# Expert weights laid out pair by pair: both experts' rows side by side on each partition

## The chip, the cores and the metric

The kernel runs on one core of a Trainium2 chip. The core has five engines that run side by side and wait for one another through semaphores: PE (TensorE, the matmuls), DVE (VectorE), ACT (ScalarE), POOL (GpSimd) and SP (SyncE, which here only issues DMAs). The 16 DMA engines of the core move data between HBM and the on-chip memory SBUF. The metric is device time in microseconds (us) of one execution, lower is better; before the change the median of three runs is 1330.92 us (1328.62 to 1336.5).

## The reference

Two layers of a hybrid encoder over 512 tokens of width 1024. Each layer is an attention block (windowed attention with sinks and a mixture of dilated attentions, gated, with a residual), then a mixture of experts. The change touches the mixture alone:

```python
glog = (t @ w_rg) + b_rg                       # top-1 of 4 groups
elog = take_group((t @ w_re) + b_re, argmax(glog))
top_v, top_i = lax.top_k(elog, 2)              # top-2 of the 8 experts of that group
combine = sum(one_hot(eid, 32) * top_w)
a = einsum('cd,edf->cef', t, w_g)              # w_g, w_u: 32 experts, 1024 x 256 each
u = einsum('cd,edf->cef', t, w_u)
z = silu(a) * u * combine
y = einsum('cef,efd->cd', z, w_d)              # w_d: 32 experts, 256 x 1024 each
```

All of it is computed in float32. Every expert's weights (2 MB for gate and up, 1 MB for down) must be read once in each layer, 96 MB a layer.

## The kernel before, in words

Each layer has an attention part (a stream of 512 KB weight tiles through `raw`, matmuls at lines 538 to 540) and an expert part. The expert part takes the 32 experts as 16 pairs (`PAIRS`), one expert on the upper and one on the lower 64 rows (`CAP`) of PE. One pair is, in order on PE: the gate and up matmuls (`up_step`, line 837, 16 for each expert), the transposes of the next pair's token rows (`turn`, line 832), the transposes of `z` (line 848), a small product that finds the rows of the pair three further on (`read_info`, line 826), and the down matmuls (`down_step`, line 853).

Weights arrive in a ring of three slots (`RING = 3`). A slot has `gu` (gate and up, 32 KB a partition) and `dn` (down, 16 KB a partition). SP issues the loads of pair p once pair p - 3 has left the slot: `load_gu` (line 388) waits for `gu_ok`, `load_dn` (line 393) for `dn_ok`. Pairs 0 and 1 are loaded ahead in 4 KB pieces (`load_piece`) during the attention part. The pairs in `PARTS` (2, 3, 14 and 15 in four parts, 13 in two) are loaded in parts with a semaphore for each (`load_gu_part`, line 398, and `load_dn_part`, line 403), so that PE can start on the first part. All of SP's loads go through one DMA queue, q1 in the profile.

POOL has a DMA queue of its own, q0. In each pair it issues a gather of token rows of 4 KB (`xg<-h_rows`, line 1742), for the pair three further on, and straight behind it a scatter of results (`y_rows<-yb`, line 1747), for the pair before. Of the 128 rows of a pair only those with a token carry data.

Results leave PE's banks through two buffers, `yb[n % 2]`: ACT copies one half (line 1186), DVE the other (line 1567). Both first wait for the scatter of pair n - 2, which reads the same buffer. Behind that copy DVE has, in its program order, `sel` for a later pair (line 1544) and then `z` of the next pair (line 1626), which that pair's down matmuls need; ACT has `sil` of the next pair (line 1190). PE's down matmuls of the next pair also wait for both copies, since they reuse banks 4 and 5.

```python
for n in range(PAIRS):                         # DVE, from line 1620 on, cut
    choose((n + 1) % 2, 2 * (n + 3), sel_ok)   # sel
    dve.wait_ge(sil_ok, n0 + n + 1)
    tt(z[:, :], bank[n % 2][:, FE:2 * FE], sil[:, :], ALU.mult).then_inc(z_ok, 1)
    ...
    y_half(n)                                  # waits dn_ok and ysc[n % 2], then yb
```

`m_hi` and `m_lo` hold the merged attention result, split in two terms, and lie where slot 2 of the ring is filled later: a part of pair 2 may be loaded when the output projection is done with one tile of 128 tokens.

Of the kernel before, what the change touches and what calls it, by code (L numbers as in the profile page):

```python
# [6 lines left out]
FP32 = mybir.dt.float32  # L7
F32R = mybir.dt.float32r
# [7 lines left out]
P = 128  # L16
T = 512
TT = T // P
D = 1024
KD = D // P  # L20
# [3 lines left out]
NE = 32  # L24
NGRP = 4
EPG = NE // NGRP
FE = 256
CAP = 64
PAIRS = NE // 2
# [3 lines left out]
RING = 3  # L33
# [97 lines left out]
def hybrid_encoder(nc, x_in, stream, gu_w, dn_w, params, g_rows, consts, masks, out):  # L131
    L = stream.shape[0]
# [4 lines left out]
    def at(name, offset, shape, dt):  # L137
        return nc.alloc_sbuf_tensor_at(name, [P, *shape], dt, offset=offset)
# [4 lines left out]
    KB = 1024  # L143
    base = after(nc.sbuf_base)
    R_X, R_C, R_W, R_H, R_Q, R_S = (base + n * KB for n in (0, 16, 31, 79, 135, 183))
    x = at("x", R_X, [TT, D], FP32)
    cst = at("cst", R_C, [C_END], FP32)
    o = R_C + 4 * C_END
# [15 lines left out]
    wts = small[:, 256:288].rearrange("p (t n) -> p t n", n=8)  # L164
    assert o <= R_C + 15 * KB - 64, o

    gu = [at(f"gu{i}", r, [2, KD, 2 * FE], FP32) for i, r in enumerate((R_W, R_H, R_Q))]
    dn = [at(f"dn{i}", r + 32 * KB, [2, 2, D], FP32) for i, r in enumerate((R_W, R_H, R_Q))]
    h_hi = at("h_hi", R_H, [KD, T], F32R)
    h_lo = at("h_lo", R_H + 16 * KB, [KD, T], F32R)  # L170
# [11 lines left out]
    pj = at("pj", R_W + 30 * KB, [2, T], FP32)  # L182
    prob = [at(f"prob{i}", a, [2, MB], FP32) for i, a in enumerate((R_Q + 30 * KB, R_Q + 36 * KB, R_W + 34 * KB))]
    pt = [at(f"pt{i}", a, [2, MB], FP32) for i, a in enumerate((R_Q + 42 * KB, R_W + 40 * KB))]
    m_hi = at("m_hi", R_Q, [TT, KD, P], F32R)
    m_lo = at("m_lo", R_Q + 16 * KB, [TT, KD, P], F32R)
    sg = at("sg", R_Q + 32 * KB, [2, 2, T], FP32)
    mab = at("mab", R_Q + 40 * KB, [2, 2, T], FP32)
    xn = at("xn", R_Q, [TT, D], FP32)
# [15 lines left out]
    xgt = at("xgt", R_H + 48 * KB, [2, KD, P], FP32)  # L205
# [58 lines left out]
    with ctx:  # L264
        bank = [ctx.enter_context(nc.psum_tensor(f"bank{i}", [P, T], FP32)) for i in range(8)]
# [41 lines left out]
        gu_ld, dn_ld = sems(*(f"gu_ld{i}" for i in range(RING))), sems(*(f"dn_ld{i}" for i in range(RING)))  # L307
        gu_part = {p: sems(*(f"gu_part{p}_{q}" for q in range(n))) for p, n in PARTS.items()}
        dn_part = {p: sems(*(f"dn_part{p}_{f}" for f in range(2))) for p in PARTS}
# [62 lines left out]
        def _(sp):  # L372
# [12 lines left out]

            def load_gu(l, p):
                s = p % RING
                sp.dma_start(gu[s][:, :, :, :].rearrange("p e k n -> p e (k n)"),
                             gu_w[bass.ds(l * PAIRS + p, 1), :, :, :].rearrange("o e p n -> p (o e) n")).then_inc(gu_ld[s], 16)

            def load_dn(l, p):
                s = p % RING
                sp.dma_start(dn[s][:, :, :, :].rearrange("p e k n -> p e (k n)"),
                             dn_w[bass.ds(l * PAIRS + p, 1), :, :, :].rearrange("o e p n -> p (o e) n")).then_inc(dn_ld[s], 16)

            def load_gu_part(l, p, q):
                w = KD // PARTS[p]
                sp.dma_start(gu[p % RING][:, :, q * w:(q + 1) * w, :].rearrange("p e k n -> p e (k n)"),  # L398
                             gu_w[bass.ds(l * PAIRS + p, 1), :, :, q * w * 2 * FE:(q + 1) * w * 2 * FE].rearrange(
                                 "o e p n -> p (o e) n")).then_inc(gu_part[p][q], 16)  # L400

            def load_dn_part(l, p, f):
                sp.dma_start(dn[p % RING][:, :, f, :],  # L403
                             dn_w[bass.ds(l * PAIRS + p, 1), :, :, f * D:(f + 1) * D].rearrange("o e p n -> p (o e) n")).then_inc(dn_part[p][f], 16)

            def load_piece(l, p, n):

                if n < 8:
                    e, k = divmod(n, 4)
                    dst, src = gu[p][:, e, 2 * k:2 * k + 2, :].rearrange("p k n -> p (k n)"), gu_w[bass.ds(l * PAIRS + p, 1), e, :, k * D:(k + 1) * D]  # L410
                    done = first_gu[p]
                else:
                    e, f = divmod(n - 8, 2)
                    dst, src = dn[p][:, e, f, :], dn_w[bass.ds(l * PAIRS + p, 1), e, :, f * D:(f + 1) * D]
                    done = first_dn[p]
                sp.dma_start(dst, src.rearrange("o p n -> p (o n)")).then_inc(done, 16)

# [11 lines left out]
            for l in range(L):  # L429
# [55 lines left out]
                def more_experts(r, p, q):  # L485
                    sp.wait_ge(dn_ok, (l + 1) * PAIRS)
                    need(sp, ov_sc, q * 16)
                    sp.dma_start(gu[0][:, :, :, :].rearrange("p e k n -> p e (k n)"),
                                 gu_w[bass.ds(l * PAIRS + p, 1), :, :, :].rearrange("o e p n -> p (o e) n")).then_inc(ov_ld, 16)
                    sp.dma_start(dn[0][:, :, :, :].rearrange("p e k n -> p e (k n)"),  # L490
                                 dn_w[bass.ds(l * PAIRS + p, 1), :, :, :].rearrange("o e p n -> p (o e) n")).then_inc(ov_ld, 16)

                overflow(sp, l, more_experts)

# [37 lines left out]
        def _(pe):  # L532
            mm = nc.tensor.matmul
# [24 lines left out]
            for l in range(L):  # L558
# [190 lines left out]
                for kp in range(4):  # L749
# [3 lines left out]
                    for t in range(TT):  # L753
                        last = out_step(0, kp, t)
# [79 lines left out]

                def up_step(b, x_s, w_s, k):
                    for e in range(2):
                        last = mm(bank[b][e * CAP:(e + 1) * CAP, :], xgt[:, x_s, k, e * CAP:(e + 1) * CAP], gu[w_s][:, e, k, :],  # L837
                                  start=k == 0, stop=k == KD - 1)
                    return last

# [10 lines left out]
                def down_step(w_s, half, f):  # L851
                    for e in range(2):
                        last = mm(bank[4 + half][e * CAP:(e + 1) * CAP, :], zt[:, f, e * CAP:(e + 1) * CAP],  # L853
                                  dn[w_s][:, e, f, half * T:(half + 1) * T], start=f == 0, stop=f == 1)
                    return last

                def down(w_s, done):
# [945 lines left out]
def lay_out(np, w):  # L1803

    w_in, L = w["w_in"], w["w_in"].shape[0]
    stream = np.zeros((L, NT, P, KD, P), np.float32)

    def tile(cols):
        return w_in[:, :, cols].reshape(L, KD, P, len(cols)).transpose(0, 2, 1, 3)

    ar = np.arange
    a_q = [np.concatenate([j * DH + ar(DH), (j + 4) * DH + ar(DH)]) for j in range(4)]
    for i, (b, kind, idx) in enumerate(QKV):
        if b == 0:
            cols = 640 + ar(P) if kind == V else 512 + ar(P) if idx == 4 else a_q[idx]
        else:
            pair = (b - 1) * P
            if kind == V:
                cols = 768 + idx * 768 + 512 + pair + ar(P)
            else:  # L1820
                cols = 768 + (idx // 2) * 768 + (idx % 2) * 256 + pair + ar(P)
        stream[:, i] = tile(cols)
    rows_a = np.concatenate(a_q)
    wa = w["w_branch_a"][:, rows_a, :].reshape(L, 4, P, D)
    wb = w["w_branch_b"].reshape(L, 2, P, D)
    for m in range(KD):
        i = NQ + 3 * m
        cols = m * P + ar(P)
        stream[:, i] = tile(3072 + cols)
        stream[:, i + 1] = tile(4096 + cols)  # L1830
        stream[:, i + 2, :, 0:4] = wa[..., cols].transpose(0, 2, 1, 3)
        stream[:, i + 2, :, 4:6] = wb[..., cols].transpose(0, 2, 1, 3)
    stream = stream.reshape(L, NT, P, D)
    wo = w["w_out"].reshape(L, 4, 2, P, 2, T)
    for dh in range(2):
        for kp in range(4):
            stream[:, NQ + NGATE + 4 * dh + kp] = wo[:, kp, :, :, dh].transpose(0, 2, 1, 3).reshape(L, P, D)

    across = [EPG * (n % NGRP) + n // NGRP for n in range(NE)]

    def up(a):
        return a[:, across].reshape(L, NE, KD, P, FE).transpose(0, 1, 3, 2, 4)

    gu_w = np.concatenate([up(w["w_exp_gate"]), up(w["w_exp_up"])], axis=-1).reshape(L * PAIRS, 2, P, KD * 2 * FE)
    dn_w = w["w_exp_down"][:, across].reshape(L, NE, 2, P, D).transpose(0, 1, 3, 2, 4).reshape(L * PAIRS, 2, P, 2 * D)
    router = np.concatenate([w["w_router_expert"][..., across], w["w_router_group"]], axis=-1)
    router = router.reshape(L, KD, P, NLOG).transpose(0, 2, 1, 3).reshape(L, P, KD * NLOG)
    bias = np.concatenate([w["b_router_expert"][..., across], w["b_router_group"]], axis=-1)
    bias = np.broadcast_to(bias[:, None, :], (L, P, NLOG))
    g_col = w["attn_norm_g"].reshape(L, KD, P).transpose(0, 2, 1)  # L1850
    order = [h for j in range(4) for h in (j, j + 4)]
    sink = np.broadcast_to(w["a_sink"][:, None, order], (L, P, 8))
    g2_col = w["ffn_norm_g"].reshape(L, KD, P).transpose(0, 2, 1)
    params = np.concatenate([router, bias, g_col, g2_col, sink], axis=-1)
    g_rows = np.broadcast_to(w["final_norm_g"][None, :], (P, D))
    return [np.ascontiguousarray(a) for a in (w["x"].reshape(T, D), stream, gu_w, dn_w, params, g_rows)]
# [16 lines left out]
```

## Time and profile before

| what | value |
|---|---|
| median of three runs | 1330.92 us (1328.62 to 1336.5) |
| time of the profiled execution | 1330.62 us |
| its span, first to last instruction | 1328.8 us |
| PE busy | 1203.0 us, 91% |
| DMA queue q1 (SP) | 58624 packets, 282.45 MB, 56.5% of 16 engines |
| DMA queue q0 (POOL) | 10592 packets, 21.71 MB, 4.4% |
| expert part of layer 0, first gate and up matmul to last result | 421.97 to 645.69 us |
| expert part of layer 1 | 1077.58 to 1303.14 us |

The profiled execution took 1.8 us more than its span, and 0.3 us less than the median. Shares are means over parts with different limits: in the attention part PE is busy and the DMA engines are mostly idle, in the expert part both are busy. The profile's packets are the units into which a transfer is cut for a DMA engine; a contiguous run on one partition gives one.

### The profile page before, as it was taken

How to read it: one execution, taken by the hardware profiler on the slowest of the kernel's cores; microseconds unless marked ns; L12 is line 12 of the kernel's file. 1: busy time of each engine (PE TensorE's matmuls, PEld its weight loads, DVE VectorE, ACT ScalarE, POOL GpSimd, SP SyncE). 2: the span in 40 equal slices, each digit the busy share in tenths (PEclk: the TensorE clock that was granted, in tenths of full speed). 3: DMA queues.
4: the chain of work that ended last, by engine and by line, in shares of the span. 5: the costliest groups of instructions: out<-in, count | busy, mean ns of one | idle time of the engine just before them, and what ended most of it. 6: DMA issues, size and time to landing. Idle time of an engine off the chain costs nothing.

```text
span 1328.8 us, 17378 instructions
## 1 busy us (share of the span) xinstructions
PE 1203.0 (91%) x6332; PEld 789.3 (59%) x6332; DVE 559.9 (42%) x1391; ACT 408.0 (31%) x828; POOL 237.2 (18%) x179
## 2 busy tenths in 40 slices
PE   6999998999989999888599999899998999988971
PEld 5777777888875343333177777778887844433320
DVE  4557765423345232221445677552333342322115
ACT  5334456333242110001334444563333411110002
POOL 0324420222201111111011434002221011111100
PEclk9999999999999999899899999999999989999996
DMA  5433311553656999999723342136437579999995
GB/s 193 119 94 105 96 56 34 206 189 95 254 187 226 421 425 423 424 420 412 309 84 87 93 118 73 33 112 220 133 107 285 175 271 416 424 423 423 419 412 215
DMA packets 69439, 305.97 MB, mean 230 GB/s; under 512 B 11968, under 2 KB 12224, under 8 KB 59120
## 3 DMA queue, kind: packets, MB, share of 16 engines
q1 hardware_dynamic: 58624, 282.45, 56.5%
q0 software_dynamic: 10592, 21.71, 4.4%
q8 instruction: 48, 0.79, 0.3%
q10 hardware_dynamic: 144, 0.77, 0.2%
q14 instruction: 31, 0.25, 0.1%
HBM read 289.68 MB, written 23.07 MB: 235 GB/s over the span
## 4 chain that ended last, share of the span: by engine, by line
PE 66%; DMA 15%; DVE 6%; SPq 5%; ACT 4%; issue 3%; DVEq 1%; POOLq 0%; ACTq 0%
PE bank L538 13%; PE bank L540 13%; PE bank L539 13%; DMA gu<-in_gu_w 12%; PE bank L837 10%; PE bank L853 4%; SPq L398 3%; DMA raw<-in_stream 2%; PE bank L647 2%; PE bank L676 2%; SPq L403 2%; PE bank L611 1%; PE bank L832 1%; PE bank L780 1%; ACT prob L1055 1%
## 5 line engine op out<-in xcount | busy, mean ns | idle before, releaser
L837 PE MATMUL bank<-gu,xgt 128*64 128x512 f32 x1024 | 240.4, 620 | 37.6 <-DMA gu<-in_gu_w 35.4
L538 PE MATMUL bank<-h_hi,w_hi 128*128 128x512 f32 x640 | 253.7, 396 | 4.3 <-DVE h_lo L1287 3.4
L540 PE MATMUL bank<-h_hi,w_lo 128*128 128x512 f32 x640 | 250.1, 391 | 0.0
L539 PE MATMUL bank<-h_lo,w_hi 128*128 128x512 f32 x640 | 249.9, 391 | 0.0
L1233 DVE TENSOR_TENSOR w_lo<-raw,w_hi 128x1024 fp32r<-128x1024 f32 x102 | 130.2, 1277 | 171.6 <-ACT w_hi L965 171.6
L837 PEld LDWEIGHTS bank<-gu,xgt 128*64 128x64 f32 x1024 | 75.2, 142 | 198.7 <-issue 151.3
L538 PEld LDWEIGHTS bank<-h_hi,w_hi 128*128 128x128 f32 x640 | 120.6, 189 | 29.5 <-issue 5.3
L540 PEld LDWEIGHTS bank<-h_hi,w_lo 128*128 128x128 f32 x640 | 120.6, 188 | 25.7
L539 PEld LDWEIGHTS bank<-h_lo,w_hi 128*128 128x128 f32 x640 | 120.6, 188 | 23.8
L965 ACT ACTIVATE w_hi<-raw 128x1024 fp32r<-128x1024 f32 x102 | 107.4, 1053 | 59.7 <-PE bank L540 56.2
L853 PE MATMUL bank<-dn,zt 128*64 128x512 f32 x512 | 116.9, 599 | 6.3 <-ACT zt L1192 2.8
L1626 DVE TENSOR_TENSOR z<-bank,sil 128x256 f32<-128x256 f32 x32 | 13.6, 424 | 229.2 <-ACT sil L1190 229.2
L1190 ACT ACTIVATE sil<-bank 128x256 f32<-128x256 f32 x32 | 12.3, 384 | 260.7 <-PE bank L837 260.7
L1742 POOL DMA_INDIRECT xg<-h_rows,slot x32 | 32.4, 1012 | 323.3 <-DVE slot L1554 302.5
L1712 POOL TENSOR_TENSOR swp<-swp,cst 128x512 f32<-128x512 f32 x34 | 46.7, 1374 | 234.0 <-DMA swp<-pj 234.0
L1727 POOL TENSOR_TENSOR mab<-mab 128x512 f32<-128x512 f32 x16 | 35.2, 2200 | 277.8 <-DVE mab L1432 277.8
L853 PEld LDWEIGHTS bank<-dn,zt 128*64 128x64 f32 x512 | 33.9, 136 | 64.8 <-issue 53.1
L1567 DVE COPY yb<-bank 128x512 f32<-128x512 f32 x32 | 22.1, 691 | 114.0 <-PE bank L853 72.7
L1301 DVE TENSOR_TENSOR rca<-pj,cst 128x512 f32<-128x512 f32 x34 | 37.5, 1102 | 60.2 <-ACT pj L1039 60.2
L1186 ACT ACTIVATE yb<-bank 128x512 f32<-128x512 f32 x32 | 19.1, 598 | 134.6 <-PE bank L853 86.4
L538 PE MATMUL bank<-w_hi,m_hi 128*128 128x512 f32 x128 | 52.3, 408 | 7.1 <-DVE w_lo L1258 7.1
L540 PE MATMUL bank<-w_hi,m_lo 128*128 128x512 f32 x128 | 50.9, 398 | 0.0
(187 smaller groups left out, 1600.1 us busy)
## 6 DMA issues: line engine op xcount, KB each, us to landing
gu<-in_gu_w SPq DMA_DIRECT2D x18, 4096.0 KB, 31.9
raw<-in_stream SPq DMA_DIRECT2D x112, 512.0 KB, 3.6
dn<-in_dn_w SPq DMA_DIRECT2D x18, 2048.0 KB, 32.6
gu<-in_gu_w SPq DMA_DIRECT2D x32, 1024.0 KB, 14.8
dn<-in_dn_w SPq DMA_DIRECT2D x20, 1024.0 KB, 19.1
gu<-in_gu_w SPq DMA_DIRECT2D x32, 512.0 KB, 5.1
swp<-pj SPq DMA_DIRECT2D x136, 64.0 KB, 2.2
dn<-in_dn_w SPq DMA_DIRECT2D x16, 512.0 KB, 5.5
```

The costliest lines, as they stand in the source:

```text
L398: sp.dma_start(gu[p % RING][:, :, q * w:(q + 1) * w, :].rearrange("p e k n -> p e (k n)"), gu_w[bass.ds(l * PAIRS + p, 1), :, :, q * w * 2 ...
L538: mm(dst, ah, bh, start=start, stop=False)
L539: mm(dst, ah, bl, start=False, stop=False)
L540: return mm(dst, al, bh, start=False, stop=stop)
L837: last = mm(bank[b][e * CAP:(e + 1) * CAP, :], xgt[:, x_s, k, e * CAP:(e + 1) * CAP], gu[w_s][:, e, k, :], start=k == 0, stop=k == KD - 1)
L853: last = mm(bank[4 + half][e * CAP:(e + 1) * CAP, :], zt[:, f, e * CAP:(e + 1) * CAP], dn[w_s][:, e, f, half * T:(half + 1) * T], start=f ...
L965: run(w_hi[i % 2][:, :], raw[:, i % 2, :], ACT.Copy).then_inc(hi_ok, 1)
L1233: tt(w_lo[i % 2][:, :], raw[:, i % 2, :], w_hi[i % 2][:, :].bitcast(FP32), ALU.subtract).then_inc(lo_ok, 1)
L1301: tt(rca[:, r % 2, :], pj[:, r % 2, :], c(C_COS, T), ALU.mult).then_inc(pj_dve, 1)
L1712: g.tensor_tensor(swp[:, r % 2, :], swp[:, r % 2, :], c(C_SIN, T), ALU.mult).then_inc(sn_ok, 1)
L1727: g.tensor_tensor(mab[:, half, 0, :], mab[:, half, 0, :], mab[:, half, 1, :], ALU.add).then_inc(sum_ok, 1)
L1742: pool.indirect_dma_start(out=xg[n % 2][:, :], out_offset=None, in_=h2_rows[:, :], in_offset=bass.IndirectOffsetOnAxis(ap=slot[:, n, 1:2]. ...
```

## The change

The two experts of a pair were two blocks in HBM, each with its 128 rows; now the pair is one block of 128 rows, and row p holds the weights of both experts for partition p, for each of the eight steps k one expert's 2 KB beside the other's. The tiles in SBUF get the same order: `gu` is `[KD, 2, 2 * FE]` in place of `[2, KD, 2 * FE]`, `dn` is `[f, e, D]` in place of `[e, f, D]`. So a load of `gu` is one run of 32 KB a partition, where it was two of 16 KB; `dn` is one of 16 KB, where it was two of 8 KB; a quarter of `gu` one of 8 KB, where it was two of 4 KB; a half of `dn` the same. The pieces of pairs 0 and 1 stay at 4 KB. `m_hi` and `m_lo` are interleaved by tile of tokens, so that a quarter of slot 2 still covers one tile's place. No instruction is added, removed or moved.

```diff
-    gu = [at(f"gu{i}", r, [2, KD, 2 * FE], FP32) for i, r in enumerate((R_W, R_H, R_Q))]
+    gu = [at(f"gu{i}", r, [KD, 2, 2 * FE], FP32) for i, r in enumerate((R_W, R_H, R_Q))]
...
-    m_hi = at("m_hi", R_Q, [TT, KD, P], F32R)
-    m_lo = at("m_lo", R_Q + 16 * KB, [TT, KD, P], F32R)
+    m_both = at("m_both", R_Q, [TT, 2, KD, P], F32R)
+    m_hi, m_lo = m_both[:, :, 0, :, :], m_both[:, :, 1, :, :]
...
             def load_gu(l, p):
                 s = p % RING
-                sp.dma_start(gu[s][:, :, :, :].rearrange("p e k n -> p e (k n)"),
-                             gu_w[bass.ds(l * PAIRS + p, 1), :, :, :].rearrange("o e p n -> p (o e) n")).then_inc(gu_ld[s], 16)
+                sp.dma_start(gu[s][:, :, :, :].rearrange("p k e n -> p (k e n)"),
+                             gu_w[bass.ds(l * PAIRS + p, 1), :, :].rearrange("o p n -> p (o n)")).then_inc(gu_ld[s], 16)
...
             def load_gu_part(l, p, q):
                 w = KD // PARTS[p]
-                sp.dma_start(gu[p % RING][:, :, q * w:(q + 1) * w, :].rearrange("p e k n -> p e (k n)"),
-                             gu_w[bass.ds(l * PAIRS + p, 1), :, :, q * w * 2 * FE:(q + 1) * w * 2 * FE].rearrange(
-                                 "o e p n -> p (o e) n")).then_inc(gu_part[p][q], 16)
+                sp.dma_start(gu[p % RING][:, q * w:(q + 1) * w, :, :].rearrange("p k e n -> p (k e n)"),
+                             gu_w[bass.ds(l * PAIRS + p, 1), :, q * w * 4 * FE:(q + 1) * w * 4 * FE].rearrange(
+                                 "o p n -> p (o n)")).then_inc(gu_part[p][q], 16)
...
-                        last = mm(bank[b][e * CAP:(e + 1) * CAP, :], xgt[:, x_s, k, e * CAP:(e + 1) * CAP], gu[w_s][:, e, k, :],
+                        last = mm(bank[b][e * CAP:(e + 1) * CAP, :], xgt[:, x_s, k, e * CAP:(e + 1) * CAP], gu[w_s][:, k, e, :],
...
-    gu_w = np.concatenate([up(w["w_exp_gate"]), up(w["w_exp_up"])], axis=-1).reshape(L * PAIRS, 2, P, KD * 2 * FE)
+    gu_w = np.concatenate([up(w["w_exp_gate"]), up(w["w_exp_up"])], axis=-1).reshape(L * PAIRS, P, 2 * KD * 2 * FE)
```

`load_dn`, `load_dn_part`, `load_piece`, `down_step` and `dn_w` change in the same way. The order of instructions shows the change in the shapes alone. SP before, the whole loads of pairs 4 and 5 (the number behind a name is the buffer, in square brackets the semaphore waited for):

```order
L388 DMA gu_61<-in_gu_w 128x2x4096 [waits gu_ok]
L393 DMA dn_64<-in_dn_w 128x2x2048 [waits dn_ok]
L388 DMA gu_62<-in_gu_w 128x2x4096 [waits gu_ok]
L393 DMA dn_65<-in_dn_w 128x2x2048 [waits dn_ok]
L388 DMA gu_60<-in_gu_w 128x2x4096 [waits gu_ok]
```

and SP with the change, at the same place:

```order
L388 DMA gu_61<-in_gu_w 128x8192 [waits gu_ok]
L393 DMA dn_64<-in_dn_w 128x4096 [waits dn_ok]
L388 DMA gu_62<-in_gu_w 128x8192 [waits gu_ok]
L393 DMA dn_65<-in_dn_w 128x4096 [waits dn_ok]
L388 DMA gu_60<-in_gu_w 128x8192 [waits gu_ok]
```

Nothing moves: the same issues stand behind the same waits, with 128 runs where there were 256.

## Rows read from the trace of the kernel before

**Rows 1.** The page: 40 slices of the span, DMA busy tenths and GB/s.

```profile
DMA  5433311553656999999723342136437579999995
GB/s 193 119 94 105 96 56 34 206 189 95 254 187 226 421 425 423 424 420 412 309 84 87 93 118 73 33 112 220 133 107 285 175 271 416 424 423 423 419 412 215
```

**Rows 2.** The chain that ended last, layer 0: start, us, what.

```profile
421.97 7.09 PE bank L837 x32
...
484.06 6.87 PE bank L837 x32
...
496.44 6.89 PE bank L837 x32
503.34 35.76 DMA gu<-in_gu_w
...
619.01 19.14 DMA gu<-in_gu_w
638.20 1.96 PE bank L837 x8
...
645.69 0.70 DVE yb L1567
```

**Rows 3.** The same chain in layer 1.

```profile
1077.58 7.09 PE bank L837 x32
...
1303.14 0.70 DVE yb L1567
```

**Rows 4.** DMA queues from 449 to 581 us: packets, MB, share of 16 engines; issues.

```profile
q1 hardware_dynamic: 4379, 50.78, 90.9%
q0 software_dynamic: 2796, 5.09, 10.1%
...
xg<-h_rows,slot POOLq DMA_INDIRECT x9, 10.7
y_rows<-yb,slot POOLq DMA_INDIRECT x9, 14.2
```

**Rows 5.** DMA queues from 612 to 629 us, where quarters are loaded.

```profile
DMA packets 1884, 6.98 MB, mean 411 GB/s; under 512 B 183, under 2 KB 183, under 8 KB 1883
...
q1 hardware_dynamic: 1739, 6.70, 98.1%
q0 software_dynamic: 144, 0.27, 4.1%
...
y_rows<-yb,slot POOLq DMA_INDIRECT x1, 7.0
```

**Rows 6.** DMA queues from 512 to 520 us, gather and scatter both under way.

```profile
q1 hardware_dynamic: 202, 3.02, 88.8%
q0 software_dynamic: 195, 0.44, 14.0%
```

**Rows 7.** The scatter issued at 508.03 us: us to landing.

```profile
y_rows<-yb,slot POOLq DMA_INDIRECT x1, 15.5
```

**Rows 8.** The last scatter of layer 0, issued at 647.22 us.

```profile
y_rows<-yb,slot POOLq DMA_INDIRECT x1, 4.7
```

**Rows 9.** DVE in order of time: start, us, engine, line; idle before.

```profile
503.76 0.43 DVE L1626 TENSOR_TENSOR z<-bank,sil 128x256 f32<-128x256 f32 x1 [5.78 <-ACT sil L1190]
...
523.67 0.69 DVE L1567 COPY yb<-bank 128x512 f32<-128x512 f32 x1 [5.41 <-DMA y_rows<-yb,slot]
524.28 0.89 DVE L1544 TENSOR_TENSOR sel<-cst,small 128x128 fp32r<-128x128 f32 x4
```

**Rows 10.** POOL in order of time.

```profile
506.72 1.01 POOL L1742 DMA_INDIRECT xg<-h_rows,slot  x1 [10.05 <-DVE slot L1554]
508.03 1.00 POOL L1747 DMA_INDIRECT y_rows<-yb,slot  x1 [0.31 <-issue]
```

**Rows 11.** PE in order of time.

```profile
523.13 8.78 PE L837 MATMUL bank<-gu,xgt 128*64 128x512 f32 x32 [1.94 <-DMA gu<-in_gu_w]
```

**Rows 12.** Busy time of each engine, granted clock, DMA share, GB/s.

```profile
core 0: us, PE busy (x) PEld busy (x) DVE busy (x) ACT busy (x) POOL busy (x), PEclk, DMA share, GB/s
509.00:521.00 12.00, 11.87 (x62) 4.63 (x58) 3.29 (x10) 1.23 (x3) 1.64 (x3) 1.00 1.01 424
521.00:533.00 12.00, 10.06 (x43) 3.61 (x42) 1.95 (x7) 0.98 (x2) 0.42 (x1) 0.86 1.03 429
```

**Rows 13.** The merged terms, by tile: ns min/median/max, first and last start.

```profile
L1121 ACT ACTIVATE m_hi<-mab x16: 631/632/633, 246.6 to 1002.4; 128x512 f32 x16
L1730 POOL TENSOR_TENSOR m_lo<-mab,m_hi x16: 1290/1296/1297, 247.5 to 1003.2; 128x512 f32 x16
```

More of the change, by code:

```diff
@@ L387, in load_gu @@
                 s = p % RING
-                sp.dma_start(gu[s][:, :, :, :].rearrange("p e k n -> p e (k n)"),
-                             gu_w[bass.ds(l * PAIRS + p, 1), :, :, :].rearrange("o e p n -> p (o e) n")).then_inc(gu_ld[s], 16)
+                sp.dma_start(gu[s][:, :, :, :].rearrange("p k e n -> p (k e n)"),
+                             gu_w[bass.ds(l * PAIRS + p, 1), :, :].rearrange("o p n -> p (o n)")).then_inc(gu_ld[s], 16)
             def load_dn(l, p):
                 s = p % RING
-                sp.dma_start(dn[s][:, :, :, :].rearrange("p e k n -> p e (k n)"),
-                             dn_w[bass.ds(l * PAIRS + p, 1), :, :, :].rearrange("o e p n -> p (o e) n")).then_inc(dn_ld[s], 16)
+                sp.dma_start(dn[s][:, :, :, :].rearrange("p f e n -> p (f e n)"),
+                             dn_w[bass.ds(l * PAIRS + p, 1), :, :].rearrange("o p n -> p (o n)")).then_inc(dn_ld[s], 16)
@@ L402, in load_dn_part @@
             def load_dn_part(l, p, f):
-                sp.dma_start(dn[p % RING][:, :, f, :],
-                             dn_w[bass.ds(l * PAIRS + p, 1), :, :, f * D:(f + 1) * D].rearrange("o e p n -> p (o e) n")).then_inc(dn_part[p][f], 16)
+                sp.dma_start(dn[p % RING][:, f, :, :].rearrange("p e n -> p (e n)"),
+                             dn_w[bass.ds(l * PAIRS + p, 1), :, 2 * f * D:2 * (f + 1) * D].rearrange("o p n -> p (o n)")).then_inc(dn_part[p][f], 16)
             def load_piece(l, p, n):
@@ L408, in load_piece @@
                 if n < 8:
-                    e, k = divmod(n, 4)
-                    dst, src = gu[p][:, e, 2 * k:2 * k + 2, :].rearrange("p k n -> p (k n)"), gu_w[bass.ds(l * PAIRS + p, 1), e, :, k * D:(k + 1) * D]
+                    dst, src = gu[p][:, n, :, :].rearrange("p e n -> p (e n)"), gu_w[bass.ds(l * PAIRS + p, 1), :, n * D:(n + 1) * D]
                     done = first_gu[p]
                 else:
-                    e, f = divmod(n - 8, 2)
-                    dst, src = dn[p][:, e, f, :], dn_w[bass.ds(l * PAIRS + p, 1), e, :, f * D:(f + 1) * D]
+                    f, e = divmod(n - 8, 2)
@@ L415, in load_piece @@
+                    dst, src = dn[p][:, f, e, :], dn_w[bass.ds(l * PAIRS + p, 1), :, (n - 8) * D:(n - 7) * D]
                     done = first_dn[p]
@@ L487, in more_experts @@
                     need(sp, ov_sc, q * 16)
[L488 to L491, printed above, removed]
+                    sp.dma_start(gu[0][:, :, :, :].rearrange("p k e n -> p (k e n)"),
+                                 gu_w[bass.ds(l * PAIRS + p, 1), :, :].rearrange("o p n -> p (o n)")).then_inc(ov_ld, 16)
+                    sp.dma_start(dn[0][:, :, :, :].rearrange("p f e n -> p (f e n)"),
+                                 dn_w[bass.ds(l * PAIRS + p, 1), :, :].rearrange("o p n -> p (o n)")).then_inc(ov_ld, 16)
                 overflow(sp, l, more_experts)
@@ L853, in down_step @@
                         last = mm(bank[4 + half][e * CAP:(e + 1) * CAP, :], zt[:, f, e * CAP:(e + 1) * CAP],
-                                  dn[w_s][:, e, f, half * T:(half + 1) * T], start=f == 0, stop=f == 1)
+                                  dn[w_s][:, f, e, half * T:(half + 1) * T], start=f == 0, stop=f == 1)
                     return last
@@ L1841, in up @@
     def up(a):
-        return a[:, across].reshape(L, NE, KD, P, FE).transpose(0, 1, 3, 2, 4)
-    gu_w = np.concatenate([up(w["w_exp_gate"]), up(w["w_exp_up"])], axis=-1).reshape(L * PAIRS, 2, P, KD * 2 * FE)
-    dn_w = w["w_exp_down"][:, across].reshape(L, NE, 2, P, D).transpose(0, 1, 3, 2, 4).reshape(L * PAIRS, 2, P, 2 * D)
+        return a[:, across].reshape(L, PAIRS, 2, KD, P, FE).transpose(0, 1, 4, 3, 2, 5)
+    gu_w = np.concatenate([up(w["w_exp_gate"]), up(w["w_exp_up"])], axis=-1).reshape(L * PAIRS, P, 2 * KD * 2 * FE)
+    dn_w = w["w_exp_down"][:, across].reshape(L, PAIRS, 2, 2, P, D).transpose(0, 1, 4, 3, 2, 5).reshape(L * PAIRS, P, 4 * D)
     router = np.concatenate([w["w_router_expert"][..., across], w["w_router_group"]], axis=-1)
```

## The prediction

> **What bounds the kernel now.** I read the 40 slices first: the change touches the expert weights, and DMA stands at 9 tenths and 411 to 425 GB/s in two stretches alone, the expert parts of the two layers [rows 1]. Next the chain of waits there. Up to 503 us it runs through PE, one pair every 12.38 us (484.06 to 496.44); from then on its longest pieces are `gu` transfers of 35.76 and 19.14 us, and the last quarter of pair 15 is used at 638.20, 7.5 us before the part ends at 645.69 [rows 2]. PE starts with pairs already in the ring, runs ahead, uses the lead up, and ends with the weights. At PE's own pace 16 pairs would take 198.1 us, plus 0.2 for the slower first pair, and end at 620.3; in layer 1, which starts at 1077.58 and ends at 1303.14, at 1275.9 [rows 2, 3]. So 25.4 and 27.2 us are lost to data that comes late.
>
> Then who uses the DMA engines. Between 449 and 581 us q1 moved 50.78 MB with 90.9% and q0 took 10.1%, together 101.2 with the small queues [rows 4]; I scale shares to 100. A pair's weights are 6.29 MB: 0.898 x 132 us x 6.29 / 50.78 = 14.69 us. One scatter is 144 packets on q0, 9 on each of 16 engines [rows 5], a gather the same, 18 a pair; a packet of q0 costs 0.100 x 132 us x 16 / 2796 = 75 ns [rows 4], so 1.36 us a pair. Together 16.05 us of DMA a pair against PE's 12.38.
>
> **What a larger packet saves.** I take a packet's time as its bytes' share and a fixed time, a. Where only 4 KB packets are loaded, q1 moved 6.70 MB, 1636 packets of data, with 98.1 of 102.6%: 0.956 x 17 us x 16 / 1636 = 159.0 ns each [rows 5]. In the whole loads each engine has 32 packets a pair, 16 of 16 KB and 16 of 8 KB, in 14.69 us. As 4 KB packets the same bytes would be 96 x 159.0 = 15.26 us; the difference, 0.57 us over 64 packets, gives a = 9.0 ns, and so 309, 609 and 1209 ns for 8, 16 and 32 KB. The last is beyond every packet in the trace. Below I price it at 1209, between 1200 (bytes alone) and 1218 (two of 16 KB).
>
> Packets saved per engine and layer, ahead of the last `gu` landing: nine whole `gu` loads 72, nine `dn` 72, pair 13 16 + 16, `gu` of pairs 3, 14 and 15 96, `dn` of 3 and 14 32. That is 304 x 9.0 ns = 2.7 us, 5.5 in both layers, if the weights still set the end.
>
> **What it does to the other queue.** POOL's gathers and scatters share the 16 engines. A scatter alone lands in 4.7 us [rows 8]; among 4 KB packets in 7.0 [rows 5]; among 16 and 8 KB packets, behind a gather, in 15.5 [rows 7]. In the 8 us in which both are under way, q1 ran 202 packets and q0 195 [rows 6]: the queues take turns, one packet each. By that reading 15.5 - 4.7 = 10.8 us is 17.7 turns behind packets of 609 ns, which is the 18 packets of a gather and a scatter. I go by it.
>
> With the change q1 has 16 packets of data and 2 that end a transfer for each pair, where it had 34; q0 still has 18. Before, q0 was through after about half of q1's packets. Now a turn behind q1 costs (14.69 - 0.15) / 18 = 0.81 us on the mean, and 18 turns with q0's own 1.36 take 15.9 us, all the DMA time of a pair. A scatter that finds q0 empty lands after 4.7 + 17.7 x 0.81 = 19.0 us. But PE brings a new gather and scatter every 12.38 us, so q0's backlog grows by 3.5 us a pair.
>
> Who waits for the scatter: the copies into `yb` two pairs on, ACT's and DVE's; queued behind DVE's copy are `sel` and then `z` of the next pair, for which PE's down matmuls wait. Already one such copy stood 5.41 us for the scatter [rows 9]; that was hidden, since PE was waiting for weights. From landing to the next scatter of the same buffer it takes 0.61 (copy to `sel`), 0.89 (`sel`), then from `z` at 503.76 to the scatter at 508.03, 4.27: 5.8 us [rows 9, 10]. PE keeps its pace while latency + 5.8 is at most two pairs, 24.8 us, so up to 19.0. The first pressed scatter stands at that limit, and each later one is 3.5 us past it, until PE is held to 15.9 us a pair, with a latency of 2 x 15.9 - 5.8 = 26 us.
>
> **The sum.** PE is held from about pair 4. It is released when q1's front comes to the smaller packets of pairs 13 to 15; at 35.76 us from issue to landing [rows 2] a load runs nearly three pairs ahead, so this is when PE is at pair 10 or 11. Seven held pairs are 7 x 3.5 = 24.7 us, eight 28.2. A PE that has stood still comes back slower: after 1.94 us of idle `gu` took 8.78 us for 6.89, at a granted clock of 0.86 over that stretch and 1.00 before, so part of it at 1.2 GHz and not 2.4 [rows 2, 11, 12]. A held pair has 3.5 us of idle. Within the holding this costs nothing, q0 sets the pace; once, at its end, it adds 1.9. Layer 0 ends at 620.3 + 24.7 + 1.9 = 646.9 with seven, 650.4 with eight (+1.2, +4.7); layer 1 at 1302.5 or 1306.0 (-0.6, +2.9). Both layers: +0.6 or +7.6 us. So what was lost to late weights is now lost to late scatters, and the weights, earlier by 2.7 us, wait for PE. I take +5.5, nearer to eight, since the scatter's limit is reached without any reserve: 1330.6 + 5.5 = 1336. The median of the runs, 1330.9, is the same to 0.3.
>
> **The rest, at nothing.** The pieces of pairs 0 and 1 keep their 4 KB. Gathers wait for the same turns, some 9 fewer, and would land in about 18 us; they are issued two pairs before use, 31.8 us at 15.9 a pair. The merged terms are 16 copies of 632 ns on ACT and 16 subtractions of 1296 ns on POOL [rows 13], of the same shape with tiles 8 KB apart and not 4; all 16 m_hi took 631 to 633 ns whatever their place, so I take 0; were each 0.1 us slower or faster it would be 3 us over both, beside PE's matmuls. PE reads 2 KB runs as before.
>
> **A rule against the rows.** Rows 6 and 7 show single packets taking turns. The Trainium skill (DMA: Bandwidth & Descriptors, "Queues, rings and completion order") has each engine change queue at packet boundaries too, but with a packet of about 9 to 17 descriptors. Then all nine of a gather would pass in one turn, and a turn of q1 would be a whole load's share of one engine, whose bytes do not change. 202 against 195 in 8 us speaks for single ones, and does not exclude the other.
>
> **The rivals.**
> *Weights still set the end.* If q0's packets pass several to a turn, the scatter waits as long as before, PE is not held, and the 5.5 us are gained: 1325. The same end if the chip cuts a run of 32 KB in two: then q1 has 26 packets a pair, more than q0's 18, and (304 - 72) x 9.0 ns = 2.1 us a layer are gained, 1326.5. For it: no packet of over 16 KB is in the trace. Against: every run up to 16 KB was one packet (512 of data and 32 that end a transfer are 544 a pair; rows 4 have 542 per 6.29 MB).
> *Scatters hold PE harder.* If a gather or scatter needs one turn more in each pair, 19 x 0.883 = 16.8 us, q0 needs more than all of q1's packets. Eight pairs are 35.2 us: layer 0 ends at 657.4, layer 1 at 1313.0, together +21.6; with seven +12.8. Middle: 1348. It decides from a latency of about 28 us. For it: 15.5 us is already 17.7 turns with nothing in reserve, and the slowest of 16 engines counts. Against: when q1 runs empty q0 gets the engines alone, which limits it.
>
> **How the numbers follow.** A change can be told from none here beyond 0.5%, 6.7 us: below 1324.2 or above 1337.6. The forecast 0.50, with its own range 1329 to 1343; the weights' case 0.28; the harder one 0.22. Slower: 0.24 of the first and all of the last, 0.46. Faster: 0.13, the weights' case where the larger packet saves more than 9 ns. Same: 0.41. The range is 1324 to 1352.
>
> **What the changed kernel's profile would show.** q1 has 92 x 128 = 11776 packets fewer than 58624 (18 + 18 + 4 + 32 + 20 issues with one run a partition less); the GB/s over whole loads up by 1%; the median scatter at 20 to 26 us where it was 14.2 [rows 4]; DVE's `z` of pairs 4 to 10 idle for PE's or its own copy, PE waiting for `z` (line 848) some 3.5 us a pair and hardly for `gu`; PE's pairs at 15.9 us from pair 4 on and 12.4 in the last five. I am wrong if scatters stay near 14 us (no single turns, or a cut run), or if PE's pairs are held well beyond 16 us, or if the 32 KB packets run at another rate than 1209 ns.

## The result, and the profile after

The changed kernel takes 1338.01 us (median of 22 runs, 1331.0 to 1343.35), the kernel before 1333.32 us on the same chips (22 runs, 1328.62 to 1336.5). The ratio is 1.0039, with a 95% interval of 1.0028 to 1.005: slower by 3.7 to 6.7 us, less than the bound of 0.5%, but clear of zero. With more runs the median of before stands 2.4 us above the 1330.92 that was known ahead. The profiled execution has a span of 1330.8 us against 1328.8; the medians decide, since profiled executions differ by more than that in parts that the change does not touch (below).

The page of the changed kernel, the DMA queues of the whole execution (packets, MB, share of 16 engines):

```profile
q1 hardware_dynamic: 46848, 282.45, 56.0%
q0 software_dynamic: 10592, 21.71, 4.4%
```

11776 packets fewer on q1 and the same bytes, as counted. A run of 32 KB is one packet. Over the whole loads, from 449 to 581 us, where [rows 4] is the answer of before:

```profile
DMA packets 4693, 56.33 MB, mean 427 GB/s; under 512 B 1552, under 2 KB 1552, under 8 KB 2588
...
q1 hardware_dynamic: 2356, 51.99, 91.9%
q0 software_dynamic: 2331, 4.25, 8.4%
...
xg<-h_rows,slot POOLq DMA_INDIRECT x8, 20.1
y_rows<-yb,slot POOLq DMA_INDIRECT x9, 26.6
```

q1 moves 51.99 MB in the stretch and not 50.78, so weights do come faster. A part of that is room left by q0, which moved 4.25 MB and not 5.09; all queues together went from 424 to 427 GB/s. The median scatter lands in 26.6 us, not 14.2. And the two queues now run packet for packet. From 500 to 580 us, inside the whole loads, before and then with the change:

```profile
q1 hardware_dynamic: 2694, 31.03, 91.7%
q0 software_dynamic: 1591, 2.81, 9.2%
```

```profile
q1 hardware_dynamic: 1441, 31.49, 91.7%
q0 software_dynamic: 1442, 2.61, 8.6%
```

Taken alone the equal counts prove little, since both queues are given 18 packets a pair; the test with added packets (turns_oob, below) shows them where 34 and 36 are given. Who waits in the expert part of layer 0 (400 to 665 us; waiter, line, what for, us in total, times, longest):

```profile
ACT yb L1185 <- DMA y_rows<-yb,slot: 119.4, 10, 14.4
DVE yb L1566 <- DMA y_rows<-yb,slot: 113.6, 10, 13.9
...
PE bank L847 <- DVE z L1625: 21.9, 9, 4.7
```

Lines are one lower than before. Of before the same view has 19.3 us for DVE's wait, 0.9 us of PE for `z` and 16.5 us of PE for `gu`; of PE waiting for `gu` nothing is left. The chain that ended last shows one round of the loop (start, us, what):

```profile
448.88 6.87 PE bank L836 x32
...
460.49 23.53 DMA y_rows<-yb,slot
484.11 0.69 DVE yb L1566
484.80 0.80 DVE sel L1543 x4
485.60 0.34 DVE z L1625
...
489.84 26.36 DMA y_rows<-yb,slot
516.29 0.69 DVE yb L1566
...
521.69 27.57 DMA y_rows<-yb,slot
549.35 0.69 DVE yb L1566
...
555.08 27.10 DMA y_rows<-yb,slot
582.27 0.69 DVE yb L1566
...
641.32 6.89 PE bank L836 x32
...
653.74 0.70 DVE yb L1566
```

In the place of the `gu` transfers of [rows 2] stand scatters. Each is followed by the copy, `sel`, `z`, a gather and the next scatter of the same buffer, 5.4 to 5.7 us from the copy's start to the scatter's. From copy to copy, which is two pairs, it takes 32.2, 33.1 and 32.9 us. PE and DVE at one of these places:

```profile
513.34 1.09 PE L831 MATMUL bank<-cst,xg 128*128 128x128 f32 x8
518.17 0.44 PE L847 MATMUL bank<-cst,z 128*128 128x128 f32 x2 [3.73 <-DVE z L1625]
...
519.08 5.35 PE L852 MATMUL bank<-dn,zt 128*64 128x512 f32 x16
```

```profile
516.29 0.69 DVE L1566 COPY yb<-bank 128x512 f32<-128x512 f32 x1 [12.93 <-DMA y_rows<-yb,slot]
516.89 0.89 DVE L1543 TENSOR_TENSOR sel<-cst,small 128x128 fp32r<-128x128 f32 x4
517.70 0.42 DVE L1625 TENSOR_TENSOR z<-bank,sil 128x256 f32<-128x256 f32 x1
```

PE has finished its transposes and waits 3.73 us for `z`, which stands behind a copy that waited 12.93 us for the scatter. After the wait the down matmuls take 5.35 us and not 3.65. The loop holds from pair 4 on, in layer 1 from pair 3. It ends when q1 comes to smaller packets (it ran 171 from 570 to 580 us and 270 from 590 to 600, q0 169 and 264): from 592 us to 653.74 the chain runs through PE, 12.37 us a pair, but for `z` of the last pair.

The expert part took 229.8 us in layer 0 (423.92 to 653.74) and 226.6 in layer 1 (1079.36 to 1305.99), before 223.7 and 225.6 [rows 2, 3]: +7.2 us together. The other parts gave -5.2 us in these two executions, though no instruction there changed, so I do not read a cause into that.

### The profile page after: what moved, and what is told of

It is laid out like the page before. It is cut to its first block, busy times and chain, and to the rows that moved or that the text cites. A ratio compares the mean times of both kernels' runs of the same rounds, so it can differ in the third digit from the quotient of the medians.

```text
span 1330.8 us, 17382 instructions
## 1 busy us (share of the span) xinstructions
PE 1204.0 (90%) x6332; PEld 792.5 (60%) x6332; DVE 561.1 (42%) x1391; ACT 406.1 (31%) x828; POOL 237.0 (18%) x179
## 4 chain that ended last, share of the span: by engine, by line
PE 62%; DMA 21%; DVE 7%; ACT 4%; issue 3%; DVEq 1%; POOL 1%; SPq 0%; POOLq 0%; ACTq 0%
DMA y_rows<-yb,slot 18%; PE bank L537 14%; PE bank L539 13%; PE bank L538 13%; PE bank L836 7%; PE bank L852 4%; DMA raw<-in_stream 2%; PE bank L646 2%; PE bank L675 2%; PE bank L610 1%; PE bank L831 1%; PE bank L779 1%; ACT prob L1054 1%; DMA yld<-y_rows 1%; DVE sel L1543 1%
## 5 line engine op out<-in xcount | busy, mean ns | idle before, releaser
L836 PE MATMUL bank<-gu,xgt 128*64 128x512 f32 x1024 | 225.2, 592 | 2.1 <-DVE xgt L1560 2.1
L852 PE MATMUL bank<-dn,zt 128*64 128x512 f32 x512 | 134.8, 675 | 5.6 <-ACT zt L1191 2.8
L852 PEld LDWEIGHTS bank<-dn,zt 128*64 128x64 f32 x512 | 37.9, 153 | 77.4 <-issue 68.5
L1300 DVE TENSOR_TENSOR rca<-pj,cst 128x512 f32<-128x512 f32 x34 | 40.3, 1185 | 55.1 <-ACT pj L1038 53.9
L537 PE MATMUL bank<-w_hi,m_both 128*128 128x512 f32 x128 | 52.5, 411 | 5.8 <-DVE w_lo L1257 5.8
L847 PE MATMUL bank<-cst,z 128*128 128x128 f32 x64 | 15.0, 320 | 41.0 <-DVE z L1625 41.0
L539 PE MATMUL bank<-w_hi,m_both 128*128 128x512 f32 x128 | 51.0, 398 | 0.0
L538 PE MATMUL bank<-w_lo,m_both 128*128 128x512 f32 x128 | 50.9, 398 | 0.0
```

The lines of the kernel that those rows point to most:

```text
L537: mm(dst, ah, bh, start=start, stop=False)
L538: mm(dst, ah, bl, start=False, stop=False)
L539: return mm(dst, al, bh, start=False, stop=stop)
L1300: tt(rca[:, r % 2, :], pj[:, r % 2, :], c(C_COS, T), ALU.mult).then_inc(pj_dve, 1)
```

## The experiments

Each was timed in turn with the kernel before, on the same chip. The ratios are against the kernel before.

| kernel | q1 packets of data a pair and engine | q0 packets | median scatter, us | ratio (95%) |
|---|---|---|---|---|
| before | 16 + 16 | 18 | 14.2 | 1 |
| changed | 8 + 8 | 18 | 26.6 | 1.0039 (1.0028 to 1.005) |
| small_packets | 16 + 16 | 18 | | 1.0002 (0.9987 to 1.0017) |
| gu16 | 16 + 8 | 18 | 15.5 | 0.9975 (0.9958 to 0.9992) |
| gu_only | 8 + 16 | 18 | 17.2 | 0.9971 (0.9954 to 0.9988) |
| packets8 | 32 + 16 | 18 | 10.4 | 1.0024 (1.0006 to 1.0041) |
| scatter_first | 8 + 8 | 18 | 29.2 | 0.9957 (0.994 to 0.9975) |
| gu16_first | 16 + 8 | 18 | 12.8 | 0.9965 (0.995 to 0.998) |
| before_first | 16 + 16 | 18 | 12.0 | 0.999 (0.9971 to 1.001) |
| turns | 16 + 16 | 22 | 14.8 | 1.0001 (0.9983 to 1.0018) |
| turns_oob | 16 + 16 | 36 | | 1.0057 (1.0036 to 1.0079) |
| turns_oob_one | 16 + 16 | 27 | | 1.0021 (1.0004 to 1.0038) |

The packets of q1 are `gu` + `dn` of a whole load; two to six more, of 4 bytes, end the transfers. The medians are those of 449 to 581 us; where none stands, the view of that stretch gives no latency.

**Is it the layout or the packets?** small_packets keeps the new layout in HBM and SBUF, `m_both` too, and issues each load, parts included, as two DMAs on one semaphore:

```diff
+GU_CUT, DN_CUT, PART_CUT = 2, 2, 2
...
             def load_gu(l, p):
-                s = p % RING
-                sp.dma_start(gu[s][:, :, :, :].rearrange("p k e n -> p (k e n)"),
+                s, w = p % RING, KD // GU_CUT
+                for q in range(GU_CUT):
+                    sp.dma_start(gu[s][:, q * w:(q + 1) * w, :, :].rearrange("p k e n -> p (k e n)"),
```

> The new layout in HBM and SBUF, but each load issued as two, so that the packets are those of before (16, 8 and 4 KB). Theory (the two queues take turns packet by packet, and q1 having fewer packets than q0 is what costs): 34 packets of q1 against 18 of q0 in each pair again, scatters at 14 us, the gu matmuls wait for weights as before, the time within 0.2% of the kernel before. Rival (the layout itself costs: HBM read at a pitch of 32 KB, or m_hi and m_lo interleaved): the time stays 0.35% above the kernel before.

1.0002, and PE waits 18.1 us for `gu` in layer 0 and 0.9 for `z`, where before it was 16.5 and 0.9. The pitch in HBM and the interleaved `m_hi` and `m_lo` cost nothing beyond the interval, 0.17%; the change's loss of 0.39% lies in how its loads are cut.

**Packet count or packet size?** gu16 cuts the whole `gu` alone (`GU_CUT, DN_CUT, PART_CUT = 2, 1, 1`), gu_only the whole `dn` alone (`1, 2, 1`).

> The changed kernel with the whole gu load cut into two issues of 16 KB a partition; dn at 16 KB and the parts at 8 KB stay. Theory: 16 + 8 + 3 = 27 packets of q1 a pair, more than q0's 18, so no backlog; scatters at 15 to 17 us, PE waits for gu and not for z, 232 packets of 9 ns saved a layer: 0.3% faster than the kernel before (-4.2 us). Rival (PE is held whenever scatters become slower than before, whatever the packet count): still slower than before by 0.1 to 0.3%.

> The changed kernel with gu at 32 KB, but the whole dn load cut into two issues of 8 KB a partition. Theory: 8 + 16 + 3 = 27 packets a pair, more than 18: scatters on the mean at 14 to 17 us though single turns cost up to 1.2 us; faster than before by 0.3% (-4.3 us). Rival (packets of 32 KB are the trouble by their size, since a q0 packet waits 1.2 us behind one): scatters over 20 us and the time as the changed kernel's, 0.3% above before.

Both are faster than before, by 0.25 and 0.29%, and in both PE waits for `gu` as before and for `z` hardly. gu_only, layer 0, 410 to 665 us:

```profile
DVE yb L1577 <- DMA y_rows<-yb,slot: 49.1, 8, 9.8
PE bank L847 <- DMA gu<-in_gu_w: 15.6, 14, 3.9
PE bank L858 <- DVE z L1636: 1.8, 2, 0.9
```

gu_only has the same packets of 32 KB as the changed kernel, and differs only in 8 packets more a pair. So a large packet is harmless by itself; what flips, between 27 and 18 packets of q1 a pair, is whether q1 has more than q0. No run lies between the two. DVE's waits for a scatter did rise, from 19.3 to 49.1 us, but they end before PE needs `z` or nearly so: PE waits 1.8 us for it in all, 0.9 before. The median scatter, 17.2 us, is a little over the 14 to 17 expected.

**The two slopes.** packets8 sets `GU_CUT, DN_CUT, PART_CUT = 4, 2, 2`.

> The new layout with all whole loads cut to 8 KB packets (gu in four issues, dn in two), parts as before at 4 and 8 KB. A slope for both terms. Theory: scatter among whole loads at 4.7 + 17.7 x 0.31 = 10.2 us; 16 packets more in each of nine pairs, 144 x 9 ns = 1.3 us a layer, 0.2% slower than before (+2.6 us). Rival (the latency comes from the bytes queued, not from packets): scatter still at 14 us.

10.4 us against 10.2, and 0.24% against 0.2. The scatter follows the size of q1's packets, and the time the number of them, over a factor of two in each.

**Is the scatter what holds PE?** scatter_first changes only POOL's order in the changed kernel:

```diff
                 for n in range(PAIRS):
+                    if n >= 4:
+                        pool.wait_ge(ya_ok, n0 + n - 3)
+                        pool.wait_ge(yd_ok, n0 + n - 3)
+                        scatter(n - 4, ysc[n % 2])
                     if n >= 2:
                         pool.wait_ge(xgt_ok, n0 + n - 1)
                     pool.wait_ge(ix_ok, n0 + n + 1)
                     gather(n, xg_ld[n % 2])
-                    if n >= 4:
-                        pool.wait_ge(ya_ok, n0 + n - 3)
-                        pool.wait_ge(yd_ok, n0 + n - 3)
-                        scatter(n - 4, ysc[n % 2])
```

> The changed kernel with POOL's scatter of a pair issued ahead of the next gather and of the wait for its indices, some 11 us earlier. Theory: q0 still has 18 packets a pair for q1's 18, so its backlog still grows by 3.5 us a pair, but the copy into yb has 11 us more before it is late; PE is held later and for fewer pairs, in the end by the gather of the next token rows; the end is set by the weights again: 0.3% faster than the kernel before, 0.6% faster than the changed one. Rival (scatter latency is not what holds PE, or the larger packets slow something else): as the changed kernel, 0.3% above before.

0.9957: faster than the changed kernel by 0.8% and, by 0.43%, than the one before. Its scatters are slower still, 29.2 us at the median, but they start some 10 us earlier (the second of layer 0 at 450.64 us where the changed kernel has 460.49). The waits of layer 0, 410 to 665 us:

```profile
DVE yb L1566 <- DMA y_rows<-yb,slot: 25.2, 5, 6.4
PE bank L831 <- DMA xg<-h_rows,slot: 15.2, 6, 4.5
PE bank L847 <- DVE z L1625: 0.9, 1, 0.9
```

DVE's wait fell from 113.6 to 25.2 us, PE's for `z` from 21.9 to 0.9, and PE now waits 15.2 us for gathers (the backlog is still there), yet the end is set by weights again: its chain has a `gu` transfer of 28.50 us ending at 638.71, 7.6 us before the last copy. In layer 1 it is the last half of `dn`, a transfer of 32.80 us ending at 1297.80, 2.0 us before the last copy. That the backlog moved to the gather is as expected. The gain is 5.7 us (3.3 to 8.0) against a priced saving of 5.5.

before_first makes the same swap in the kernel before, gu16_first in gu16.

> The kernel before with the scatter issued ahead of the gather. Theory: nothing waited long for a scatter there, the weights set the end; within 0.15% of before, scatters a turn of 9 shorter. Rival (the order helps by itself, so that its effect on the changed kernel would prove nothing): 0.3% or more faster than before.

> Both: gu cut into two issues of 16 KB a partition, and the scatter issued ahead of the gather. Theory: 27 packets of q1 a pair, no backlog, no wait for a scatter at all; weights set the end as with the cut alone, a little less for the last scatters: 0.35% faster than the kernel before. Rival (the order matters by itself): clearly faster than the cut alone, by over 0.3%.

0.999 with an interval that holds 1, and 0.9965 against gu16's 0.9975, inside each other's intervals. So the order does little where q1 has enough packets, and does 0.8% where it has not. Which of scatter_first and gu16_first is the better is not settled, their intervals overlap.

**Turns without bytes.** The last test leaves all weights as before and adds packets to q0 alone. turns failed in its premise:

```diff
                     if n >= 4:
+                        for i in range(2):
+                            if l or n > 4:
+                                pool.wait_ge(tiny_ok[i], (l * (PAIRS - 4) + n - 4) * 16)
+                            pool.dma_start(small[:, 65 + 11 * i:67 + 11 * i], consts[:, 2 * i:2 * i + 2]).then_inc(tiny_ok[i], 16)
                         pool.wait_ge(ya_ok, n0 + n - 3)
```

> The kernel before, with two more DMAs on POOL's queue in each pair from the fourth on, 8 bytes for each of 128 partitions, 2 KB in all. They move next to no bytes, but 18 packets more: q0 has 36 a pair against q1's 34. Theory (turns by packet): q0 cannot keep up with PE's pace, its scatters grow past 20 us, PE waits for z as in the changed kernel and the time rises by 0.3 to 1.2% though no weight packet is any larger. Rival (what counts is size, not the number of packets): scatters within 2 us of 14.2 and the time within 0.2% of before.

1.0001 and scatters at 14.8 us. The page of turns shows why:

```profile
q0 software_dynamic: 12128, 21.77, 4.5%
```

1536 packets more for 48 DMAs are 32 each, 2 an engine, where 9 were meant: rows of 8 bytes are joined. It added 4 turns a pair and not 18, so it tells nothing against the theory and little for it. turns_oob puts real turns in, two gathers a pair whose indices are all out of bounds, behind the scatter:

```diff
                         scatter(n - 4, ysc[n % 2])
+                        if l or n >= 6:
+                            pool.wait_ge(idle_ld[n % 2], (l * (PAIRS - 4) // 2 + (n - 4) // 2) * 32)
+                        for i in range(2):
+                            pool.indirect_dma_start(out=x[:, 2 * (n % 2) + i, :], out_offset=None, in_=h2_rows[:, :],
+                                                    in_offset=bass.IndirectOffsetOnAxis(ap=cst[:, C_THR + 7:C_THR + 8].bitcast(U32), axis=0),
+                                                    bounds_check=T - 1, oob_is_err=False).then_inc(idle_ld[n % 2], 16)
...
```

At the end of a layer POOL also waits for the last of these gathers; that wait is in the part left out.

> The kernel before, with two more gathers in each pair from the fourth on, issued on POOL's queue behind the scatter; all their indices lie out of bounds, so they move nothing. The 8-byte DMAs of the earlier run turned out to be joined to one packet for each engine; an index out of bounds is a packet of 4 bytes of its own, as half the rows of every gather already are. So q0 has 36 packets a pair against q1's 34, with next to no bytes more. Theory (turns by packet): at PE's pace of 12.4 us q0 falls behind by 3 to 4 us a pair, scatters reach 20 to 26 us, PE waits for z some 15 to 25 us a layer, held to about 16 us a pair; 0.3 to 1.0% slower than before. Rival (what counts is the size of q1's packets or the bytes of q0): scatters within 2 us of 14.2 and the time within 0.2%.

1.0057. Three scatters of the chain in layer 0 take 27.2, 28.7 and 30.2 us, more than the 20 to 26 expected. The page has q0 at 17504 packets (6912 more, 144 each) with 21.74 MB and so no bytes more. The waits of layer 0, 410 to 665 us, are those of the changed kernel, and the copy at 513.83 shows the same stall:

```profile
DVE yb L1568 <- DMA y_rows<-yb,slot: 101.8, 8, 15.0
...
POOL x L1765 <- DMA x<-h_rows,cst: 25.0, 7, 4.5
...
PE bank L849 <- DVE z L1627: 20.6, 7, 4.1
```

```profile
513.83 0.69 DVE L1568 COPY yb<-bank 128x512 f32<-128x512 f32 x1 [13.84 <-DMA y_rows<-yb,slot]
```

From 500 to 580 us, where q1 is given 34 packets a pair as before and q0 36:

```profile
q1 hardware_dynamic: 2695, 31.05, 91.8%
q0 software_dynamic: 2695, 2.60, 9.4%
```

q1 ran as many packets as in the kernel before (2694) and q0 exactly as many as q1, not 36 for 34: with work waiting in both, the queues take turns packet by packet, though q0's moved next to nothing. Weight packets of before, nothing more to move, and PE waits for `z` and never for `gu`. POOL itself also waits, 25.0 us, for the added gathers of two pairs before; that is the same backlog, though a part of the loss may come through it. turns_oob_one has one such gather a pair:

> The same with one such gather more a pair: q0 has 27 packets against q1's 34. Theory: no backlog builds up, scatters stay below 19 us and PE waits for gu; within 0.15% of before. Rival (each DMA more on POOL's queue costs by its issue or its latency, in proportion): half of what two cost.

1.0021 (1.0004 to 1.0038), above the 0.15% that was allowed. PE's waits are as before (16.2 us for `gu`, 0.9 for `z`), so no backlog held it, though DVE's waits for scatters rose to 42.9 us; what the 0.2% is stays open. It is a third of what two cost and not half, but the intervals do not separate the two.

## Why the prediction was right, and where it was off

**The saving.** 9.0 ns a packet and 5.5 us over both layers were derived for a transfer larger than any in the trace. scatter_first, where weights set the end, gained 5.7 us; gu16 and gu_only were expected at -4.2 and -4.3 and gained 3.3 and 3.9; packets8 lost 3.2 for 2.6. The term holds within the intervals. The packets' own records in the changed kernel's trace, from 449 to 581 us, agree: their median is 309 ns for 8 KB, 611 for 16 KB and 1213 for 32 KB, where 309, 609 and 1209 were derived.

**Single turns.** This was the choice on which all hung. The 10.4 us of packets8 for 10.2, the 26.6 us of the changed kernel for 26, and the equal counts of turns_oob bear it out. The Trainium skill (DMA: Bandwidth & Descriptors, "Queues, rings and completion order") has engines change between queues at packet boundaries, which these runs bear out. Its 9 to 17 descriptors to a packet do not fit here: a gather or scatter is 144 packets for 128 rows and 16 ends [rows 5], each row of 4 KB or index out of bounds by itself, and in turns_oob q0 ran 2695 of these to q1's 2695. The 8 rows of 8 bytes that each engine has in turns did go as one packet.

**The limit of the loop.** From the copy to the next scatter 5.8 us were priced, and it took 5.4 to 5.7. Two held pairs took 32.2 to 33.1 us in layer 0 where 31.8 were priced; all of the excess is in the scatters, 26.4 to 27.6 us in the chain for 26. What lengthens them, such as the slowest of 16 engines, no run separates. PE's clock costs next to nothing inside the loop, as the working said: in the chain the rounds of 5.7 us run through PE's transposes of `z`, which took 0.69 us where they take 0.44 elsewhere, and the round of 5.4 us does not. The granted clock over two stretches of two held pairs each (us, busy time by engine, clock, DMA share, GB/s):

```profile
484.50:516.50 32.00, 27.47 (x124) 10.85 (x124) 6.40 (x21) 2.32 (x7) 4.04 (x4) 0.89 1.01 430
516.50:549.50 33.00, 26.35 (x124) 10.22 (x124) 6.43 (x21) 2.45 (x7) 4.04 (x4) 0.95 1.01 430
```

Below 1.00, so PE was granted 1.2 GHz and not 2.4 for part of each. But the slow down matmuls, four in layer 0 with 5.35 to 6.40 us for 3.65, are not what the next copy waits for. The first of them and the copy behind it:

```profile
487.26 5.99 PE L852 MATMUL bank<-dn,zt 128*64 128x512 f32 x16
```

```profile
500.10 0.69 DVE L1566 COPY yb<-bank 128x512 f32<-128x512 f32 x1 [12.41 <-DMA y_rows<-yb,slot]
```

The matmuls end at 493.25, and the copy still waits for its scatter until 500.10. Only the last, 6.40 us at 585.42 when PE comes free, adds to the time: 2.7 us, where 1.9 were priced. In layer 1 PE came free at its full pace, with 3.65 us, and this term was nothing.

**The sum.** Over PE's own 198.3 us it allowed 26.6 us a layer with seven held pairs and 30.1 with eight, 1.9 for the clock in each; the parts took 31.5 and 28.3 us. In layer 0 seven pairs, 4 to 10, took 117.3 us (474.31 to 591.65): without the 2.7 for the clock 16.4 each, where 15.9 were priced, and pair 3 was 0.9 us late. In layer 1 eight pairs, 3 to 10, took 127.1 us (1116.53 to 1243.62), 15.9 each. So the price of a held pair was right in layer 1 and too low in layer 0, and the number of pairs was eight in one and seven in the other. +5.5 us was taken, the profiled expert parts gave +7.2, and the medians +4.7. That the end came so near to the one of before is in part luck: two causes of 25 to 30 us changed places.

**The release.** It was to come with PE at pair 10 or 11, worked out from a load that takes 35.76 us to land. It came there, but the load's lead had shrunk to 23.3 us at the median. SP issued the first part of pair 13 at 578.89 us, when PE had done the gate and up matmuls of pair 10, and from then on q1's packets became smaller.

**At nothing.** The pieces, PE's reads and `m_both` were put at nothing, and small_packets shows them so within its interval. Gathers were to land in about 18 us; the median is 20.1, and PE waited 0.5 us for them in layer 0.

**The rivals.** The weights' case (1325) would have come true with single turns only if q1 had kept more packets than q0: gu_only and gu16 are that case. The harder one (1348) was to decide from a latency of about 28 us and has 16.8 us a held pair. Layer 0, with scatters of up to 27.9 us and 16.4 us a pair, lies between it and the forecast; layer 1, with 27.3 and 15.9, has the forecast's price. Whether a turn more in some pairs is the cause, no run shows.

## What to carry to other kernels

Where a stream of large transfers shares the DMA engines with a stream of small ones that someone waits for, count packets of both per unit of work. Here each small packet waited for one large one, and where the large stream had no more packets than the small one (18 to 18, 34 to 36), the small stream's latency grew from 14 us to 26 and more until its consumer stalled, with not a byte more moved. At 27 to 18 PE hardly waited for it. Merging runs was worth 9 ns a packet, here 0.4%, and crossing that count cost more: the changed kernel is 0.7% slower than gu_only. What helped was to cut one of the loads, or to issue the small transfer as soon as its data was ready. And look for what is queued behind a wait that now costs nothing: the copy into `yb` had 5.41 us of idle in the kernel before [rows 9], hidden because PE was waiting for weights at the time.

## What the runs showed of the hardware that was not expected

- A contiguous run of 32 KB on a partition is one packet, of 1213 ns at the median, and the other queue gets one packet for each: 1441 to 1442 in 80 us.
- A gather whose indices are all out of bounds costs 9 turns on each engine, as a full one does: 144 packets for each (turns_oob). Their 4 bytes take 9 ns (the median in the trace), but each waits its turn behind a packet of weights: with two such gathers a pair, three scatters of the chain take 27.2 to 30.2 us, where the median before was 14.2.
- Rows of 8 bytes of a plain DMA on the same queue were joined to 2 packets an engine, ends included (turns).
